# Decoder layer on eight cores: two products on zeros in the first stage, and the squared ReLU on ScalarE alone

**Trace summary.** How to read it: one execution, slowest core, us unless ns; L and a number is a source line. 1 busy time by engine, 2 the same in 40 slices (tenths; PEclk the granted TensorE clock), 3 DMA queues, 4 the chain that set the end, 5 groups by cost and what they waited for, 6 DMA issues and landing times.

```text
span 425.8 us, 5854 instructions; the slowest of 8 cores (424.7 to 425.8 us)
## 1 busy us (share of the span) xinstructions
PE 417.4 (98%) x2289; PEld 350.4 (82%) x2289; DVE 317.4 (75%) x453; ACT 267.9 (63%) x358; POOL 2.8 (1%) x7
## 2 busy tenths in 40 slices
PE   8999999999999999999999999999999999999994
PEld 4888888998877777877779989889998788888883
DVE  1795835638967672769986298985559999999896
ACT  3762711426744637487778376786847888877772
POOL 0010000000000000000000000000000000000000
PEclk9888888888888888899999999999999999999999
DMA  7998130019995342475558999889547999999951
GB/s 195 335 326 299 62 139 0 2 34 317 321 321 192 113 185 98 179 216 195 202 199 256 322 336 342 291 262 322 213 177 249 300 315 337 344 339 336 346 202 49
DMA packets 17051, 98.64 MB, mean 232 GB/s; under 512 B 2304, under 2 KB 3584, under 8 KB 6144
## 3 DMA queue, kind: packets, MB, share of 16 engines
q1 hardware_dynamic: 16592, 97.55, 68.5%
q10 hardware_dynamic: 432, 0.73, 0.5%
HBM read 97.74 MB, written 0.52 MB: 231 GB/s over the span
## 4 chain that ended last, share of the span: by engine, by line
PE 82%; DVE 10%; DMA 5%; ACT 2%; issue 1%; SPq 0%; ACTq 0%
PE bank L1201 14%; PE bank L1208 13%; PE bank L1203 12%; DVE w_lo L737 7%; PE bank L1169 5%; DMA raw<-in_weights 5%; PE bank L1184 5%; PE bank L1185 5%; PE bank L1188 5%; PE bank L1489 2%; PE bank L1244 2%; PE bank L1250 2%; PE bank L1491 2%; PE bank L1490 2%; PE bank L1247 2%; PE bank L1644 2%
## 5 line engine op out<-in xcount | busy, mean ns | idle before, releaser
L737 DVE TENSOR_TENSOR w_lo<-raw,w_hi 128x1024 fp32r<-128x1024 f32 x168 | 196.8, 1220 | 46.1 <-ACT w_hi L379 45.1
L379 ACT ACTIVATE w_hi<-raw 128x1024 fp32r<-128x1024 f32 x168 | 167.9, 1053 | 40.3 <-PE bank L1208 14.6
L1201 PE MATMUL bank<-w_hi,own_hi 128*128 128x512 f32 x208 | 82.5, 414 | 0.4 <-DVE hid L1104 0.4
L1203 PE MATMUL bank<-w_hi,own_lo 128*128 128x512 f32 x176 | 71.4, 406 | 0.0
L1208 PE MATMUL bank<-w_lo,own_hi 128*128 128x512 f32 x208 | 58.1, 403 | 0.0
L1201 PEld LDWEIGHTS bank<-w_hi,own_hi 128*128 128x128 f32 x208 | 40.7, 197 | 9.5 <-issue 1.2
L1208 PEld LDWEIGHTS bank<-w_lo,own_hi 128*128 128x128 f32 x208 | 40.9, 197 | 8.6
L1203 PEld LDWEIGHTS bank<-w_hi,own_lo 128*128 128x128 f32 x176 | 35.0, 199 | 6.4
L865 DVE TENSOR_TENSOR rope_a<-bank,cos_t 128x512 f32<-128x512 f32 (+1 forms) x18 | 10.4, 576 | 14.4 <-PE bank L1188 8.8
L389 ACT ACTIVATE pT<-bank 128x512 f32<-128x512 f32 (+1 forms) x20 | 9.4, 514 | 15.8 <-PE bank L1169 15.8
L1184 PE MATMUL bank<-w_hi,mem_hi 128*128 128x256 f32 x64 | 18.5, 289 | 0.0
(11 more groups left out here) (210 smaller groups left out, 711.7 us busy)
## 6 DMA issues: line engine op xcount, KB each, us to landing
raw<-in_weights SPq DMA_DIRECT2D x84, 1024.0 KB, 9.4
x_feat<-in_x_turned SPq DMA_DIRECT2D x8, 320.0 KB, 10.7
gates<-in_gate_bias SPq DMA_DIRECT2D x1, 1024.0 KB, 9.5
raw<-in_weights SPq DMA_DIRECT2D x1, 768.0 KB, 9.0
past_raw<-in_x_turned SPq DMA_DIRECT2D x1, 512.0 KB, 14.2
gain<-in_g_mem SPq DMA_DIRECT2D x1, 512.0 KB, 10.8
gain<-in_g_cross SPq DMA_DIRECT2D x1, 512.0 KB, 11.5
mem_tile<-in_mem SPq DMA_DIRECT2D x1, 512.0 KB, 12.2
```

The costliest lines, as they stand in the source:

```text
L379: act.activation(w_hi_t[c % W_RING][:, cols], raw[RAW_SLOT[c]][:, cols], ACT.Copy).then_inc(w_hi, 1)
L737: dve.tensor_tensor(w_lo_t[c % W_RING][:, cols], raw[RAW_SLOT[c]][:, cols], w_hi_t[c % W_RING][:, cols].bitcast(F32), ALU.subtract).then_i ...
L1201: pe.matmul(dst, hi[:, 4 * part + k, :], whi, start=part == 0 and k == 0, stop=False)
L1203: pe.matmul(dst, lo[:, 4 * part + k, :], whi, start=False, stop=False)
```

**Timings so far.**

| What | Value |
|---|---|
| median of 3 runs | 429.27 us (428.28 to 429.27) |
| profiled execution | 427.67 us, span 425.8 us on its slowest core |
| mean granted clock, die 0 and die 1 | 0.926 and 0.925 |
| busy: TensorE, VectorE, ScalarE | 417.4, 317.4, 267.9 us |
| 320 to 360 us (MLP): TensorE, VectorE, ScalarE | 39.63, 39.42, 32.18 us; DMA share 0.94 |
| 360 to 400 us (MLP): TensorE, VectorE, ScalarE | 40.00, 36.81, 32.11 us; DMA share 0.99 |
| `hid` on VectorE, 128x512, from 285 us on | 8 times, mean 746 ns |
| `relu` on ScalarE, 128x512, from 285 us on | 8 times, mean 686 ns |
| ScalarE square of 128x1024 (line 395) | 1048 ns |
| granted clock 18 to 175 us, and 180 us to the end | 0.81, and 1.00 |

**Task.**

```python
def rmsnorm(x, g):
    return x * lax.rsqrt(jnp.mean(x * x, axis=-1, keepdims=True) + EPS) * g

# mixer: projections, dilated and sliding-window attention, gated sum
h = rmsnorm(x, g_mix);  proj = h @ w_in
x = x + (sigmoid(gA) * (A @ w_branch_a) + sigmoid(gB) * (B @ w_branch_b)) @ w_out
# cross-attention to 256 memory tokens, 4 heads
x = x + cross(rmsnorm(x, g_cross), rmsnorm(mem, g_mem)) @ w_co
# MLP
h = rmsnorm(x, g_mlp)
a = jax.nn.relu(h @ w_1)
x = x + (a * a) @ w_2
return rmsnorm(x, g_final)
```

**Modification.** Behind the first of the six steps of the first stage TensorE makes two products of a zero tile with 192 zero columns, into the bank that the first zeros went to. In the MLP ScalarE makes `hid` alone: it writes the scaled ReLU there and squares it in place. VectorE has no part in it, `relu` has no buffer any more, and TensorE refills a bank after the ReLU has read it, where it waited for the square.

```diff
+PAUSE, PAUSE_COLS = (2,), 192
...
-            def mlp_relu(i):
+            def mlp_hidden(i):
                 act.wait_ge(w_used, w1_chunk(i, 1) + 1)
-                if i >= 2:
-
-                    act.wait_ge(hid_done, i - 1)
-                elif i == 0:
+                if i == 0:
                     act.wait_ge(xpv, 2)
                     act.wait_ge(rs_done, G_MLP + 1)
-                act.activation(relu[:, i % 2, :], bank[(4, 7)[i % 2]][:, :], ACT.Relu,
-                               scale=rs[:, N_MLP:N_MLP + 1]).then_inc(relu_done, 1)
+                elif i >= 2:
+
+                    act.wait_ge(tr_done, TURN[f"h{i - 2}"] + 1)
+                h = hid[:, i % 2, :]
+                act.activation(h, bank[(4, 7)[i % 2]][:, :], ACT.Relu, scale=rs[:, N_MLP:N_MLP + 1]).then_inc(relu_done, 1)
+                act.wait_ge(relu_done, i + 1)
+                act.activation(h, h, ACT.Square).then_inc(hid_done, 1)
...
-            def mlp_square(i):
-
-                dve.wait_ge(relu_done, i + 1)
-                if i >= 2:
-
-                    dve.wait_ge(tr_done, TURN[f"h{i - 2}"] + 1)
-                dve.scalar_tensor_tensor(out=hid[:, i % 2, :], in0=bank[(4, 7)[i % 2]][:, :], scalar=rs[:, N_MLP:N_MLP + 1],
-                                         in1=relu[:, i % 2, :], op0=ALU.mult, op1=ALU.mult).then_inc(hid_done, 1)
...
+            def fill(count, cols):
+                for n in range(count):
+                    pe.matmul(bank[7][:, 0:cols], zeros[:, 0:P], zeros[:, P:P + cols], start=True, stop=True)
+
             pe.wait_ge(first_in, 16)
-            for n in range(FILL):
-                pe.matmul(bank[7][:, 0:FILL_COLS], zeros[:, 0:P], zeros[:, P:P + FILL_COLS], start=True, stop=True)
+            fill(FILL, FILL_COLS)
...
                 if k == 3:
                     ins.then_inc(w_used, 1)
+                if k < len(PAUSE):
+
+                    fill(PAUSE[k], PAUSE_COLS)
...
             def mlp_first(i, part, beside=None, at=2):
                 if i >= 2 and part == 0:
 
-                    pe.wait_ge(hid_done, i - 1)
+                    pe.wait_ge(relu_done, i - 1)
```

More of the change, by code:

```diff
@@ L213, in hybrid_block @@
             "region_swa", 2 * NEAR_TOKENS, [("ksT", F32, NEAR_TOKENS), ("vs", F32, NEAR, P)], [("qxT", F32, KD, P)])
-        (sp, pT), (xp, xpT), (relu, hid), x_feat, (ang, turns_), (_, raw9) = overlay(
+        (sp, pT), (xp, xpT), (hid,), x_feat, (ang, turns_), (_, raw9) = overlay(
             "region_soft", 4 * 3 * WIN, [("sp", F32, 2, 3 * WIN), ("pT", F32, 2, 3 * WIN)],
             [("xp", F32, XH, MEM), ("xpT", F32, 2 * XH, P)],
-            [("relu", F32, 2, NCOL), ("hid", F32, 2, NCOL)], [(f"x_feat{i}", F32, NEAR_TOKENS) for i in range(4)],
+            [("hid", F32, 2, NCOL)], [(f"x_feat{i}", F32, NEAR_TOKENS) for i in range(4)],
             [("ang", F32, TILES, 32), ("turns_", F32, TILES, 32)], [("pad_s", F32, NCOL), ("raw9", F32, CW)])
@@ L688, in _ @@
             next_split(w1_chunk(0, 1))
-            mlp_relu(0)
+            mlp_hidden(0)
             next_split(w1_chunk(1, 1))
             for i in range(FB - 2):
-                mlp_relu(i + 1)
+                mlp_hidden(i + 1)
                 mlp_turned(i)
@@ L700, in _ @@
             next_split(w1_chunk(FB - 1, 1))
-            mlp_relu(FB - 1)
+            mlp_hidden(FB - 1)
             next_split(w2_chunk(FB - 2))
@@ L1114, in _ @@
             next_split(w1_chunk(0, 1))
-            mlp_square(0)
             next_split(w1_chunk(1, 1))
             for i in range(FB - 2):
-                mlp_square(i + 1)
                 mlp_low(i)
@@ L1126, in _ @@
             next_split(w1_chunk(FB - 1, 1))
-            mlp_square(FB - 1)
             next_split(w2_chunk(FB - 2))
```

**Predicted.** TensorE was taken to bound the kernel wherever the change acts. Zeros +0.65 us and MLP part -0.5 us gave about +0.1 us; half of 0.6 us from a later clock drop brought 428.9 us, range 425.5 to 430.3 us.

**Effect.** The kernel now needs 4.8% less time.

| | time |
|---|---|
| before, median of 6 runs | 429.41 us (428.28 to 429.79) |
| after, median of 6 runs | 418.25 us (408.50 to 429.31) |
| after, the three runs in which every core kept its clock | 408.50, 408.98, 409.03 us |
| ratio of those three to before | 0.9523, 95% interval 0.9505 to 0.9541 |

The six runs after are of two kinds: in three every core's mean granted clock was 0.994 or more, and in the other three (427.47 to 429.31 us) just one pair of neighbouring cores (0 and 1, or twice 4 and 5) had 0.923 to 0.929, and the slowest core sets the time. In the profiled execution before, all eight cores had 0.924 to 0.928. The profiled execution after took 408.98 us, with clocks of 0.994 to 0.997.

A forecast was written before the change was run, and what follows sets the result against it.

The forecast's parts named there:

- put the drop off by some 4 us: First stage: the clock's 6 us to its drop start anew behind the zeros, giving back 0.6 us, half of it counted.
- The branch "about 406 us": From the first stage on: the pause keeps the clock from falling at all, up to 22.7 us gained; one chance in ten.
- The price of the zeros: Behind the first step of the first stage: two products on 192 zero columns push everything after them, +0.65 us.
- The MLP part: MLP stage: TensorE gets back only its wait for VectorE's square, 0.37 us recorded, about 0.5 us with the matmul's modelled tail.
- The feared way to slower: MLP: extra ScalarE work delays rounded weights by 0.3 us in six of eight blocks; with the zeros' 0.65 us, 431.5 us.

**Why the prediction was wrong.**

**The main cause.** In three of the six runs after, the time was 20 us shorter, because the two products on zeros behind the first step kept TensorE's granted clock at 1.00 on all eight cores, where in the kernel before it had fallen to 0.81 at about 15 us and stayed there up to 176 us. All six runs before took 428.28 to 429.79 us. The runs that decide were made on another occasion, all on one chip. There the kernel before lost its clock on at least one pair of neighbouring cores in 17 of 17 runs, and the changed kernel without its zeros in 14 of 14 (426.97 to 430.20 us). With the zeros 4 of 5 runs kept the clock on every core and took 407.49 to 408.97 us, 0.9536 times the time before. The windows of core 2 before, around the fall and the return (granted clock third from the end):

```profile
14.50:15.00 0.50, 0.50 (x4) 0.42 (x3) 0.50 (x2) 0.00 (x0) 0.00 (x0) 1.00 1.12 309
...
15.00:15.50 0.50, 0.50 (x4) 0.42 (x3) 0.50 (x1) 0.00 (x0) 0.00 (x0) 0.86 0.81 211
...
15.50:16.00 0.50, 0.50 (x4) 0.41 (x3) 0.04 (x1) 0.15 (x1) 0.00 (x0) 0.81 0.87 328
...
175.50:176.00 0.50, 0.50 (x4) 0.41 (x3) 0.50 (x1) 0.39 (x1) 0.00 (x0) 0.81 0.00 0
...
176.50:177.00 0.50, 0.50 (x4) 0.41 (x3) 0.50 (x2) 0.50 (x2) 0.00 (x0) 1.00 0.00 0
```

**The step that failed** was the weight given to the clock. The prediction took as likeliest that the zeros would put the drop off by some 4 us (+0.6 us back, counted half) and gave one chance in ten to their preventing it, because "0.65 us of zeros is little against 160 us of load". That compares the zeros with the wrong thing. In the 16 cores profiled with a fall (all eight of the kernel before, all eight of the change without the zeros) the clock left 1.00 once, 6 to 9 us into the real data, and was back 159 to 161 us later (two of the cores had a short stretch at 0.50 inside), while TensorE stayed as busy as before (50.00 us from 100 to 150 us and again from 200 to 250 us, on core 2 of the kernel before). What counted was whether the fall was set off at all, and the zeros stand about 2.5 us ahead of it (12.7 against 15.1 us in the kernel before). The branch "about 406 us" came true in three of the six runs of the result and in 4 of 5 on the other occasion. On two other chips the kernel before seldom lost its clock (8 of 42 runs), so there was little to give back there.

**Its size.** The prediction priced the kept clock by how much faster products of 512 columns ran. 161 us at 0.226 instead of 0.263 us a product is 161 x (1 - 0.226 / 0.263) = 22.6 us, less the zeros' 0.7 = 21.9. The same four products of low by high parts, behind the return of the clock, in the profiles before and after:

```profile
180.03 1.07 PE L1208 MATMUL bank<-w_lo,own_hi 128*128 128x512 f32 x4
```

```profile
160.32 1.07 PE L1200 MATMUL bank<-w_lo,own_hi 128*128 128x512 f32 x4
```

The gain there is 19.7 us, so the term was 2.2 us too large. Narrow products gained less than wide ones. The first and the seventeenth of a row of products of 256 columns, before (at 0.81) and after (at 1.00):

```profile
75.11 0.30 PE L1185 MATMUL bank<-w_lo,act_hi 128*128 128x256 f32 x1
...
77.24 0.30 PE L1188 MATMUL bank<-w_hi,act_lo 128*128 128x256 f32 x1
```

```profile
67.79 0.29 PE L1177 MATMUL bank<-w_lo,act_hi 128*128 128x256 f32 x1
...
69.70 0.28 PE L1180 MATMUL bank<-w_hi,act_lo 128*128 128x256 f32 x1
```

Sixteen took 2.13 and 1.91 us, a ratio of 0.90, where 0.226 / 0.263 is 0.86. There are 120 of them in the stretch, 16 us before, so they account for about 0.6 us of the 2.2. Another 0.64 us is a wait of TensorE between 100 and 150 us, which it has after and didn't have before (busy 49.36 of 50 us, and 50.00). The rest was not traced. Behind the cross-attention scores, which start 19.8 us earlier than before, a further 1.2 us was lost, with ScalarE's waits for weights at 12.2 us instead of 5.6. So 18.6 us of span remained.

**The price of the zeros** was right: forecast 0.65 us, 0.67 in the timeline of the changed kernel. The zeros alone, at full clock, gave a ratio of 1.0011 (0.9999 to 1.0024), which fits that price and is not clear of 1.

**The MLP part** was about right: forecast -0.5 us from one wait of TensorE for VectorE's square; with the MLP part alone the ratio was 0.9993 (0.9972 to 1.0014), about -0.3 us and not clear of zero, and that wait was gone. In the profile after, the lead over before grows from 19.8 to 20.4 us at its place (the next product starts at 319.22 instead of 339.62 us). A wait that the trace before doesn't show came up in the last block of two profiles at full clock: with the zeros alone TensorE waited 1.15 us for VectorE's square there, with the MLP part alone 1.31 us for ScalarE's. The square on ScalarE took 634 ns, where half of a 1048 ns one had been taken. The feared way to slower, ScalarE's splits coming late, showed little: with the whole change run again the matmuls of its slowest core had no wait from 285 us on, and in the profile after only 0.74 us in two waits. VectorE was not the fullest engine there, as the prediction says, but second to TensorE (39.42 against 39.63 us in 40); nothing in the forecast hangs on it.

**The range** of 425.5 to 430.3 us was built around one state of the clock. The kernel has two common ones, 20 us apart, and the trace before showed the price of both. Three of the six runs (427.47 to 429.31 us) lie inside it and three (408.50 to 409.03 us) over 16 us below it, so the median of 418.25 us tells more of how many executions lost their clock than of the kernel. The prediction's sums are also loose by 0.2 us: its terms give 429.27 + 0.15 - 0.3 = 429.1 us and not 428.9, and its way to slower 429.27 + 0.65 + 1.8 = 431.7 us and not 431.5.

The Trainium skill, page "TensorE: Matmul & The Clock Gate", section "Seeing it yourself", describes a peak-current limiter that takes a whole die to 13/16 of the clock under dense matmuls, holds it while the load lasts, and is not tripped by operands that are all zeros. The level agrees with this case (13/16 = 0.8125, measured 0.81). No run here had zeros alone; that 0.67 us of them among real data made the fall rarer goes the same way, but does not test it. The extent and the hold do not agree: in one run of the changed kernel cores 0 and 1 had means of 0.929 and 0.926 while cores 2 and 3 of the same die had 0.997 and 0.995, and the clock came back at 176 us and stayed at 1.00 from 200 to 250 us of the kernel before, under matmuls that kept TensorE busy for 50.00 of 50 us. The measurement decides.

**What stays open.** That the zeros make the fall rare on a chip that otherwise always shows it is shown, for the changed kernel; the zeros without the MLP part did not run on such a chip. Why they work is not shown. Real data of the same length in their place (6 of 15 runs fell, against 8 of 42 before), an idle gap (3 of 13) and zeros ahead of the first step (1 of 10) ran only on chips where the kernel before seldom falls. Against the thought that any pause is enough stands one core: in the profile of the change without the zeros its TensorE was idle for 0.60 us between the first two steps, and its clock fell all the same. A lighter load at the right moment, the delay of what follows, and a changed timing of the eight cores against each other all remain possible.

**What to carry to other kernels.**

Here the granted clock was a state that was set off once and paid for over 160 us, and no direct measure of the load. Where a trace shows 0.81 in an early stretch and 1.00 in later, equally dense ones, the first microseconds of real data are a cheap place to try, here at 0.7 us against 20. Judge such a change by how many executions lose their clock on one chip, beside the kernel before on the same chip: here the same kernel took 410 us on one and 429 us on another, and an A/B on the wrong chip would have called the zeros useless. At full clock, an instruction taken off VectorE, busy in 39.4 of 40 us, gave about 0.3 us and at most 1.1, as TensorE's one short wait for it had said.

**What the hardware showed that was not expected.**

Neighbouring cores (0 and 1, 2 and 3, 4 and 5, 6 and 7) lost their clock in pairs, and not all pairs at the same time. In an execution of the change without the zeros the clock of core 0 fell between 16 and 17 us, where that of core 2 had fallen between 15 and 16, each counted from the core's own first instruction. Windows of core 0 (granted clock third from the end):

```profile
14.00:16.00 2.00, 2.00 (x10) 1.65 (x10) 1.53 (x2) 0.29 (x2) 0.00 (x0) 1.00 0.92 266
...
16.00:17.00 1.00, 1.00 (x6) 0.83 (x5) 0.08 (x1) 1.00 (x2) 0.00 (x0) 0.96 1.06 356
...
17.00:18.00 1.00, 1.00 (x5) 0.83 (x4) 1.00 (x1) 1.00 (x2) 0.00 (x0) 0.81 1.00 315
...
175.00:176.00 1.00, 1.00 (x6) 0.82 (x5) 1.00 (x2) 1.00 (x2) 0.00 (x0) 0.93 0.00 0
```

Both had their clock back within a microsecond of 176 us, so their stretches at 0.81 differ in length, 159 and 161 us, and a later start of one core does not explain it all. Chips differed widely: with the kernel before, pairs of cores lost their clock in 7 of 108 cases on one chip, 2 of 60 on a second and 55 of 68 on a third.

The mean clocks of single cores form steps. One fall gives 0.92 to 0.93; 448.34 us came with 0.864 on cores 0 and 1, and the runs of 464 to 465 us with 0.81 to 0.82 on their slowest cores. As an estimate from the 161 us stretch at 0.81 (0.8125, that is 0.1875 off), the mean is 1 - 0.1875 x 161 / 426 = 0.929 for one stretch, 1 - 0.1875 x 322 / 446 = 0.865 for two, and 0.8125 where it lasts throughout. That suggests, but does not show, that a fall which is set off again lasts a whole stretch longer; no such execution was profiled.
